# Latent attention's rotary, query and key projections: two matmuls per k tile instead of three, with a copy and an add per output tile

## The chip, the cores and the metric

The kernel runs on one core of a Trainium2 chip. The metric is the device time of one execution in microseconds (us). Three runs of the kernel before gave 2391.81, 2391.85 and 2393.09 us, median 2391.85. The engines of the core are TensorE (PE in the rows, its weight loads PEld), VectorE (DVE), ScalarE (ACT), GpSimd (POOL) and SyncE (SP), which issues the DMAs. They run side by side and meet only at semaphores.

## The reference

Two layers of a streaming encoder over 256 tokens, each with a token mixer, a cross attention and a gated convolution FFN. The change touches only the mixer of layer 0, multi-head latent attention:

```python
def _mla(h, cos, sin, w_down, q_norm, w_uq, kv_norm, w_ukv, w_o):
    down = h @ w_down
    c_q = _rmsnorm(down[..., :Q_LORA], q_norm)
    c_kv = _rmsnorm(down[..., Q_LORA:Q_LORA + KV_LORA], kv_norm)
    k_rope = _apply_rope(down[..., Q_LORA + KV_LORA:], cos, sin)
    q = (c_q @ w_uq).reshape(b, s, MLA_HEADS, NOPE_DIM + ROPE_DIM)
    q_rope = _apply_rope(q[..., NOPE_DIM:], cos[:, :, None], sin[:, :, None]).transpose(0, 2, 1, 3)
    kv = (c_kv @ w_ukv).reshape(b, s, MLA_HEADS, NOPE_DIM + V_DIM)
    ...
        sc = (jnp.einsum('bhqd,bhkd->bhqk', qn, k_nope)
              + jnp.einsum('bhqd,bkd->bhqk', qr, k_rope)).astype(jnp.float32) * scale
        p = jax.nn.softmax(jnp.where(allowed, sc, -jnp.inf), axis=-1).astype(v.dtype)
        return jnp.einsum('bhqk,bhkd->bhqd', p, v)
```

There are 16 heads of 128 and a latent width (LORA) of 512. All inputs and weights are float32.

## The kernel before, in words

**Split operands.** Activations lie with features on the 128 partitions and the 256 tokens in the free dimension. For accuracy every weight and every operand is kept as two reduced-precision parts, high and low. A product is then w_hi·a_hi + w_hi·a_lo + w_lo·a_hi. Operand tiles hold both parts side by side, 256 columns of a_hi and 256 of a_lo.

**The weight stream.** All weights come in 802 units of 128x1024 floats through a ring of four buffers (w_raw). SyncE issues the DMA. ScalarE writes w_hi (`split`, L469) three units ahead of TensorE, and VectorE writes w_lo = w_raw − w_hi (L846). The ring's slot is free again when TensorE has used the unit that lay in it (`chunks_done`) and VectorE has split it.

**Two forms of a unit on TensorE** (`unit`, argument `parts`). With `parts=2` a k tile takes one matmul of 512 columns (L1309: w_hi against a_hi and a_lo together, into the two halves of a bank) and one of 256 columns (L1316: w_lo against a_hi, into the first half). The bank then holds two halves that have to be added: ScalarE copies the second half to `low` (`take_low`, L476) and VectorE adds it to the first half, into `tot` (`take_sum`, L851). `low` and `tot` have two buffers each; `low_copied` and `tile_summed` count the tiles of the whole program, so a copy of tile t waits until tile t−2 has been summed. With `parts=1` a k tile takes three matmuls of 256 columns, all into the first half (L1311, L1312, L1316), and the consumer reads the bank directly (`whole`). `in_one_part` says which phases of the plan are in one part and so don't count in the tile numbers.

**The latent attention stage.** `mla_stage(p)` runs for the eight pairs of heads: p = 0 (no attention beside it), p = 1, and p = 2 to 7 in a hardware loop of two stages. On TensorE a stage is: the rotary unit r (one output tile of 4 k tiles, bank 7, or 4 at p = 0); the scores of the first head of the pair before (`mla_scores`, L1378 to L1383, bank 4); the query unit q (two output tiles); the rotation of the rotary tile (`rot`, L1411); the transposes of the first head's probabilities (`transpose_probs`, L1391, bank 5); the scores of the second head; the key unit k (two tiles); the first head's value product (`mla_values`, L1400, L1401); the transposes of the second head's probabilities; the value unit v, tokens on the partitions (`token_unit`, L1331 to L1333); and the second head's value product.

VectorE in a stage: split of unit v0+3; row maxima of the first head (`row_tops`, L919, L922); the r tile times the norm's 1/rms into rope_a (L862); split; normalising of the first head's probabilities (`normalise`, L927, L930); split; q tile 0 times 1/rms; row maxima of the second head; q tile 1; the rotation's three operations (`rotate`, L978, L979, L982); normalising of the second head; split; and then the k tiles, v, and the low parts of the heads' outputs. ScalarE in a stage: four splits, the two exponentials (L520), the copies of the transposed probabilities (L526) and of the heads' outputs (L530). Every engine follows its own written order; nothing is reordered at run time. At p = 0 and p = 1 ScalarE and VectorE also split tiles of the memory input (L487, L868), and GpSimd sums squares of the memory (L404 to L410).

Of the kernel before, what the change touches and what calls it, by code (L numbers as in the profile page):

```python
# [33 lines left out]
P = 128  # L34
# [21 lines left out]
def in_one_part(phase):  # L56


    return phase[:4] not in ("memk", "gate") and phase[:2] not in ("wo", "up", "sq", "sk") and \
        (phase[:3] != "out" or phase[-2:] == "_3")  # L60
# [105 lines left out]
def build(nc, stream, x_in, mem_in, pos_in, cols_in, mats_in, masks_in, out):  # L166
# [3 lines left out]
    with ctx:  # L170
# [64 lines left out]
        sq = sb("sq", [P, TOK])  # L235
# [224 lines left out]
        def _(a):  # L460
# [67 lines left out]
            def head_hi(o, dst, bank, at=HERE):  # L528
                a.wait_ge(pv_done, at.head(o + 1))
                nc.scalar.activation(dst, banks[bank][:, 0:TOK], ACT.Copy).then_inc(o_hi, 1)  # L530
# [57 lines left out]
            def mla_stage(p, at, attend):  # L588
# [6 lines left out]
                def early_memory(i):  # L595

                    if at is HERE:
                        for k in EARLY_MEMORY.get((p, i), ()):
                            mem_hi(0, k)
                split(v0 + AHEAD, at)  # L600
                early_memory(0)
                split(v0 + 1 + AHEAD, at)
                early_memory(1)
                if p == 0:
                    root("ckv", rstd_kv)
                if attend:
                    exps(s, SEGS, SOFT, 4, at)
                split(v0 + 2 + AHEAD, at)
                early_memory(2)
# [5 lines left out]
                if attend:  # L615
                    head_hi(s, head_dst(s, at), 6, at)
                    copy_pt(s + 1, 3 * P, 5, at)
                if attend:
# [220 lines left out]
        def _(dve):  # L839
# [191 lines left out]
            def mla_stage(p, at, attend):  # L1031
# [14 lines left out]
                if attend:  # L1046
                    row_tops(s, SEGS, SOFT, 4, at)
                    times_rstd(rope_a, whole(f"r{p}", 0, 0, 7, at), rstd_q).then_inc(rope_in, 1)
                split(v0 + 1 + AHEAD, at)
                early_memory(1)  # L1050
                if p == 0:
                    dve.wait_ge(kr_zero, 1)
                    rotate(0, [(slice(0, ROPE), kr_sb[0:ROPE, 0, :]), (slice(ROPE, P), kr_sb[ROPE:P, 1, :])], 5)
                    find_rstd("ckv", rstd_kv, 6, D_MODEL / LORA)
                    times_rstd(rope_a, whole("r0", 0, 0, 4), rstd_q).then_inc(rope_in, 1)
                if attend:
                    normalise(s, SEGS, at)
                split(v0 + 2 + AHEAD, at)
                early_memory(2)
                times_rstd(q_sb[:, e, 0, :], whole(f"q{p}", 0, 0, qb, at), rstd_q).then_inc(scaled, 1)  # L1060
                if attend:
                    row_tops(s + 1, SEGS, SOFT, 4, at)
                times_rstd(q_sb[:, e, 1, :], whole(f"q{p}", 0, 1, qb + 1, at), rstd_q).then_inc(scaled, 1)
                rotate(p + 1, [(ALL, qr_sb[:, e, :])], 7, at)
# [7 lines left out]
                for j in range(2):  # L1072
                    times_rstd(k_sb[:, e, j, :], whole(f"k{p}", 0, j, kb + j, at), rstd_kv).then_inc(scaled, 1)
                store_v(lambda t: v_sb[:, e, t, :], qb, 2 * HEAD_DIM, rstd_kv, f"v{p}", 0, at)
# [216 lines left out]
        def _(pe):  # L1291
# [121 lines left out]
            def mla_stage(p, at, attend):  # L1413
# [10 lines left out]
                if p == 0:  # L1424
                    pe.wait_ge(op_lo, OP0["cq"] + LT)
                unit(v0, latents, P, lambda j: 7 if p else 4, from_cq, True, True, free_r, at, 1)
                if attend:
# [4 lines left out]
                def free_q(j):  # L1432
                    if p:
                        pe.wait_ge(scaled, at.scaled(4 * p + j - 1))
                    elif j == 1:
                        pe.wait_ge(mean_ready, NORM["cq"] + 1)
                unit(v0 + 1, latents, 2 * P, lambda j: qb + j, from_cq, True, True, free_q, at, 1)
                if p == 0:
# [13 lines left out]
                if p == 0:  # L1452
                    pe.wait_ge(op_lo, OP0["ckv"] + LT)
                unit(v0 + 2, latents, 2 * P, lambda j: kb + j, from_ckv, True, True, free_k, at, 1)
                if p == 0:
# [378 lines left out]
```

## Time and profile before

| | |
|---|---|
| median of 3 runs | 2391.85 us |
| profiled execution | 2391.88 us, span 2389.7 us |
| granted TensorE clock, mean | 0.996 of full |
| PE busy (modelled) | 2357.6 us (99%), 14608 matmuls |
| DVE busy | 1679.2 us (70%) |
| ACT busy | 1234.0 us (52%) |
| chain that ended last | PE 93%, DVE 6%, ACT 1% |
| DMA | 432.42 MB, mean 181 GB/s |

The span is the time between the first and the last recorded instruction of the profiled execution. Busy time of matmuls is modelled, since they overlap; the distance from the start of one matmul to the start of the next tells more. An entry "[0.65 <-DVE attn L930]" behind a row is idle time of that engine before the instruction, and what ended it. The latent attention stages lie between 62 and 200 us of the span; p = 1 starts its scores at 88.98 us, p = 2 at 106.95, p = 3 at 123.33, then 138.86, 154.39, 169.91 and 185.45 us.

### The profile page before, as it was taken

How to read it: one execution, taken by the hardware profiler on the slowest of the kernel's cores; microseconds unless marked ns; L12 is line 12 of the kernel's file. 1: busy time of each engine (PE TensorE's matmuls, PEld its weight loads, DVE VectorE, ACT ScalarE, POOL GpSimd, SP SyncE). 2: the span in 40 equal slices, each digit the busy share in tenths (PEclk: the TensorE clock that was granted, in tenths of full speed). 3: DMA queues.
4: the chain of work that ended last, by engine and by line, in shares of the span. 5: the costliest groups of instructions: out<-in, count | busy, mean ns of one | idle time of the engine just before them, and what ended most of it. 6: DMA issues, size and time to landing. Idle time of an engine off the chain costs nothing.

```text
span 2389.7 us, 41908 instructions
## 1 busy us (share of the span) xinstructions
PE 2357.6 (99%) x14608; PEld 2107.5 (88%) x14608; DVE 1679.2 (70%) x2474; ACT 1234.0 (52%) x1860; POOL 300.7 (13%) x305
## 2 busy tenths in 40 slices
PE   9899999999999999999999999999999999999997
PEld 8799898888888888889899998889888888888897
DVE  8876678777877875555755556778778778775544
ACT  5445455655555654444555445455556556564442
POOL 7500225000000000111320000315000000001110
PEclk9999999999999999999999999999999999999999
DMA  7444554555555656555554445545555555556553
GB/s 260 145 137 162 187 176 156 193 189 184 192 187 183 194 191 204 190 189 185 177 177 164 163 164 170 191 160 174 188 184 192 189 180 195 192 180 197 187 187 122
DMA packets 122071, 432.42 MB, mean 181 GB/s; under 512 B 13424, under 2 KB 17776, under 8 KB 121968
## 3 DMA queue, kind: packets, MB, share of 16 engines
q1 hardware_dynamic: 118992, 423.94, 53.3%
q0 software_dynamic: 1440, 5.24, 0.7%
q10 hardware_dynamic: 1536, 1.80, 0.2%
q8 instruction: 72, 1.18, 0.2%
q14 instruction: 31, 0.25, 0.0%
HBM read 428.83 MB, written 2.10 MB: 180 GB/s over the span
## 4 chain that ended last, share of the span: by engine, by line
PE 93%; DVE 6%; ACT 1%; issue 0%; DMA 0%; DVEq 0%; SPq 0%; ACTq 0%
PE bank L1309 49%; PE bank L1316 28%; PE bank L1311 3%; PE bank L1312 3%; DVE w_lo L846 2%; PE bank L1331 2%; PE bank L1333 2%; PE bank L1332 2%; DVE h L868 1%; PE bank L1400 1%; ACT w_hi L469 0%; PE bank L1401 0%; PE bank L1391 0%; PE bank L1381 0%; DVE x L903 0%; PE bank L1491 0%
## 5 line engine op out<-in xcount | busy, mean ns | idle before, releaser
L846 DVE TENSOR_TENSOR w_lo<-w_raw,w_hi 128x1024 fp32r<-128x1024 f32 x802 | 1004.5, 1255 | 533.1 <-ACT w_hi L469 531.7
L469 ACT ACTIVATE w_hi<-w_raw 128x1024 fp32r<-128x1024 f32 x802 | 845.6, 1058 | 751.1 <-PE bank L1316 675.4
L1309 PE MATMUL bank<-h,w_hi 128*128 128x512 f32 x3392 | 1047.5, 396 | 3.2 <-DVE h L868 1.9
L1316 PEld LDWEIGHTS bank<-h,w_lo 128*128 128x128 f32 x3664 | 661.5, 188 | 138.8
L1316 PE MATMUL bank<-h,w_lo 128*128 128x256 f32 x3664 | 701.0, 279 | 0.0
L1309 PEld LDWEIGHTS bank<-h,w_hi 128*128 128x128 f32 x3392 | 525.9, 189 | 16.0 <-DVE h L868 2.1
L1309 PE MATMUL bank<-act,w_hi 128*128 128x512 f32 x1632 | 513.2, 396 | 0.0
L1316 PEld LDWEIGHTS bank<-act,w_lo 128*128 128x128 f32 x2272 | 403.9, 189 | 72.5
L1316 PE MATMUL bank<-act,w_lo 128*128 128x256 f32 x2272 | 443.5, 280 | 0.0
L1309 PEld LDWEIGHTS bank<-act,w_hi 128*128 128x128 f32 x1632 | 248.4, 189 | 0.1
L1311 PE MATMUL bank<-act,w_hi 128*128 128x256 f32 x640 | 168.9, 288 | 0.4 <-DVE attn L862 0.4
L1312 PE MATMUL bank<-act,w_hi 128*128 128x256 f32 x640 | 166.6, 284 | 0.0
L406 POOL TENSOR_TENSOR sq<-x 128x256 f32<-128x256 f32 x101 | 117.6, 1165 | 359.5 <-DVE x L903 354.6
L773 ACT ACTIVATE act<-tmp 128x256 f32 (+1 forms) x88 | 36.8, 418 | 180.7 <-DVE tmp L1224 180.7
L404 POOL TENSOR_TENSOR acc<-x 128x256 f32<-128x256 f32 x7 | 4.3, 614 | 994.1 <-DVE x L903 990.4
L763 ACT ACTIVATE tmp<-tmp,cols 128x256 f32<-128x256 f32 x176 | 104.5, 594 | 46.2 <-DVE tmp L862 46.1
L1311 PEld LDWEIGHTS bank<-act,w_hi 128*128 128x128 f32 x640 | 123.7, 193 | 2.3 <-issue 0.6
L1312 PEld LDWEIGHTS bank<-act,w_hi 128*128 128x128 f32 x640 | 123.7, 193 | 0.1
L408 POOL TENSOR_TENSOR acc<-acc,sq 128x256 f32<-128x256 f32 x126 | 118.6, 941 | 9.9
L851 DVE TENSOR_TENSOR tot<-low,bank 128x256 f32<-128x256 f32 x272 | 112.3, 413 | 0.1
L1215 DVE SCALAR_TENSOR_TENSOR tmp<-tmp,cols 128x256 f32<-128x256 f32 x176 | 85.3, 485 | 23.9 <-DVE tmp L1212 1.6
L476 ACT ACTIVATE low<-bank 128x256 f32<-128x256 f32 x272 | 97.9, 365 | 0.0
(153 smaller groups left out, 1943.7 us busy)
## 6 DMA issues: line engine op xcount, KB each, us to landing
w_raw<-stream SPq DMA_DIRECT2D x802, 512.0 KB, 3.3
tmp<-mem_in POOLq DMA_DIRECT2D x10, 512.0 KB, 4.8
out<-attn SPq DMA_DIRECT2D x5, 256.0 KB, 2.7
x<-x_in SPq DMA_DIRECT2D x4, 256.0 KB, 5.3
x<-x_in SPq DMA_DIRECT2D x2, 512.0 KB, 8.5
out<-attn ACTq DMA_DIRECT2D x3, 256.0 KB, 2.2
cols<-cols_in ACTq DMA_DIRECT2D x1, 420.5 KB, 5.1
mats<-mats_in ACTq DMA_DIRECT2D x1, 320.0 KB, 5.8
```

The lines of the kernel that those rows point to most:

```text
L406: step(nc.gpsimd.tensor_tensor(sq[:, :], tile, tile, ALU.mult))
L408: step(nc.gpsimd.tensor_tensor(acc[:, :], acc[:, :], sq[:, :], ALU.add))
L469: nc.scalar.activation(w_hi[:, s, :], w_raw[:, s, :], ACT.Copy).then_inc(hi_split, 1)
L476: nc.scalar.activation(low[:, t % 2, :], banks[bank][:, TOK:2 * TOK], ACT.Copy).then_inc(low_copied, 1)
L763: nc.scalar.activation(conv[:, j % 2, :], u_ext[:, j % 2, 2:TOK + 2], ACT.Identity, scale=conv_col(2, 4 * g + j + is_up * FT, it), bias=co ...
L846: nc.vector.tensor_tensor(w_lo[:, s, :], w_raw[:, s, :], w_hi[:, s, :], ALU.subtract).then_inc(lo_split, 1)
L851: nc.vector.tensor_tensor(tot[:, t % 2, :], low[:, t % 2, :], banks[bank][:, 0:TOK], ALU.add).then_inc(tile_summed, 1)
L1215: nc.vector.scalar_tensor_tensor(conv[:, j % 2, :], u_ext[:, j % 2, 0:TOK], conv_col(0, c, it), conv[:, j % 2, :], ALU.mult, ALU.add).then ...
L1309: mm(bank[:, :], w_hi[:, s, c:c + P], a, start=first and i == 0, stop=False)
L1311: mm(bank[:, 0:TOK], w_hi[:, s, c:c + P], a[:, 0:TOK], start=first and i == 0, stop=False)
L1312: mm(bank[:, 0:TOK], w_hi[:, s, c:c + P], a[:, TOK:2 * TOK], start=False, stop=False)
L1316: ins = mm(bank[:, 0:TOK], w_lo[:, s, c:c + P], a[:, 0:TOK], start=False, stop=last and i == len(ks) - 1)
```

## The change

The r, q and k units of the eight stages go from `parts=1` to `parts=2`. Their five output tiles a stage (r, two of q, two of k) are now counted in the plan, copied by ScalarE (`take_low`) and added by VectorE (`take_sum`) before the multiplication with 1/rms, which reads `tot` instead of the bank. The key rotary unit (krope) and the v unit stay as they are.

```diff
 def in_one_part(phase):
-    return phase[:4] not in ("memk", "gate") and phase[:2] not in ("wo", "up", "sq", "sk") and \
+    return phase[:4] not in ("memk", "gate") and (phase[0] not in "rqk" or phase == "krope") and phase[:2] not in ("wo", "up", "sq", "sk") and \
         (phase[:3] != "out" or phase[-2:] == "_3")
...
# ScalarE, mla_stage
                 split(v0 + AHEAD, at)
                 early_memory(0)
+                take_low(PLAN[f"r{p}"][2], 7 if p else 4, chunk_of(f"r{p}", 0, 0), at)
                 split(v0 + 1 + AHEAD, at)
...
                 if attend:
                     exps(s, SEGS, SOFT, 4, at)
+                for j in range(2):
+                    take_low(PLAN[f"q{p}"][2] + j, qb + j, chunk_of(f"q{p}", 0, j), at)
                 split(v0 + 2 + AHEAD, at)
...
                 if attend:
                     head_hi(s, head_dst(s, at), 6, at)
+                for j in range(2):
+                    take_low(PLAN[f"k{p}"][2] + j, kb + j, chunk_of(f"k{p}", 0, j), at)
+                if attend:
                     copy_pt(s + 1, 3 * P, 5, at)
...
# VectorE, mla_stage
-                    times_rstd(rope_a, whole(f"r{p}", 0, 0, 7, at), rstd_q).then_inc(rope_in, 1)
+                    times_rstd(rope_a, take_sum(PLAN[f"r{p}"][2], 7, at), rstd_q).then_inc(rope_in, 1)
...
-                    times_rstd(rope_a, whole("r0", 0, 0, 4), rstd_q).then_inc(rope_in, 1)
+                    times_rstd(rope_a, take_sum(PLAN["r0"][2], 4), rstd_q).then_inc(rope_in, 1)
...
-                times_rstd(q_sb[:, e, 0, :], whole(f"q{p}", 0, 0, qb, at), rstd_q).then_inc(scaled, 1)
+                times_rstd(q_sb[:, e, 0, :], take_sum(PLAN[f"q{p}"][2], qb, at), rstd_q).then_inc(scaled, 1)
...
-                times_rstd(q_sb[:, e, 1, :], whole(f"q{p}", 0, 1, qb + 1, at), rstd_q).then_inc(scaled, 1)
+                times_rstd(q_sb[:, e, 1, :], take_sum(PLAN[f"q{p}"][2] + 1, qb + 1, at), rstd_q).then_inc(scaled, 1)
...
-                    times_rstd(k_sb[:, e, j, :], whole(f"k{p}", 0, j, kb + j, at), rstd_kv).then_inc(scaled, 1)
+                    times_rstd(k_sb[:, e, j, :], take_sum(PLAN[f"k{p}"][2] + j, kb + j, at), rstd_kv).then_inc(scaled, 1)
...
# TensorE, mla_stage
-                unit(v0, latents, P, lambda j: 7 if p else 4, from_cq, True, True, free_r, at, 1)
+                unit(v0, latents, P, lambda j: 7 if p else 4, from_cq, True, True, free_r, at)
...
-                unit(v0 + 1, latents, 2 * P, lambda j: qb + j, from_cq, True, True, free_q, at, 1)
+                unit(v0 + 1, latents, 2 * P, lambda j: qb + j, from_cq, True, True, free_q, at)
...
-                unit(v0 + 2, latents, 2 * P, lambda j: kb + j, from_ckv, True, True, free_k, at, 1)
+                unit(v0 + 2, latents, 2 * P, lambda j: kb + j, from_ckv, True, True, free_k, at)
```

Some lines have new numbers in the changed program: L846 is L852 there, L851 is L857, L862 is L868, L919 is L925, L922 is L928, L927 is L933, L930 is L936, L978 is L984. The names starting with attn are pieces of one buffer (q, k, v, rotary and probability tiles).

ScalarE at p = 0, from the split of unit v0+3 to the memory tile, before:

```order
L469 ACTIVATE w_hi<-w_raw 128x1024 x2
L482 ACTIVATE attn_49<-attn_49 128x258
L484 ACTIVATE attn_49<-attn_49 128x258
L469 ACTIVATE w_hi<-w_raw 128x1024
L487 ACTIVATE h<-tmp,cols 128x256
```

and now:

```order
L469 ACTIVATE w_hi<-w_raw 128x1024
L476 ACTIVATE low<-bank4 128x256
L469 ACTIVATE w_hi<-w_raw 128x1024
L482 ACTIVATE attn_49<-attn_49 128x258
L484 ACTIVATE attn_49<-attn_49 128x258
L476 ACTIVATE low<-bank0 128x256
L476 ACTIVATE low<-bank1 128x256
L469 ACTIVATE w_hi<-w_raw 128x1024
L487 ACTIVATE h<-tmp,cols 128x256
```

The copy of the r tile (bank 4) stands between the first two splits, and both q copies stand ahead of the third split. The one of bank 1 is the third counted tile of the program, so it also waits until VectorE has summed the first (the r tile).

VectorE at p = 1 (later stages have the same order without the memory tile, L868), from the r tile of bank 7 to the split behind the first head's normalising, before:

```order
L862 TENSOR_TENSOR attn_49<-bank7,attn_49 128x256
L846 TENSOR_TENSOR w_lo<-w_raw,w_hi 128x1024
L868 SCALAR_TENSOR_TENSOR h<-tmp,cols,h 128x256
L927 RECIPROCAL small<-small 128x2
L930 TENSOR_SCALAR attn_49<-attn_49,small 128x128
L930 TENSOR_SCALAR attn_49<-attn_49,small 128x256
L846 TENSOR_TENSOR w_lo<-w_raw,w_hi 128x1024
```

and now:

```order
L857 TENSOR_TENSOR tot<-low,bank7 128x256
L868 TENSOR_TENSOR attn_49<-tot,attn_49 128x256
L852 TENSOR_TENSOR w_lo<-w_raw,w_hi 128x1024
L874 SCALAR_TENSOR_TENSOR h<-tmp,cols,h 128x256
L933 RECIPROCAL small<-small 128x2
L936 TENSOR_SCALAR attn_49<-attn_49,small 128x128
L936 TENSOR_SCALAR attn_49<-attn_49,small 128x256
L852 TENSOR_TENSOR w_lo<-w_raw,w_hi 128x1024
```

One add stands ahead of the normalising of the first head's probabilities, with everything else in its old order.

VectorE in the same stage, from q tile 0 (bank 2) to the second head's normalising, before:

```order
L862 TENSOR_TENSOR attn_49<-bank2,attn_49 128x256
L919 TENSOR_REDUCE small<-bank4 128x1 x2
L922 TENSOR_SCALAR small<-small 128x2
L862 TENSOR_TENSOR attn_49<-bank3,attn_49 128x256
L978 TENSOR_TENSOR attn_49<-attn_49 128x256
L979 TENSOR_TENSOR attn_49<-bank7,attn_49 128x256
L982 TENSOR_TENSOR attn_49<-attn_49 128x256
L927 RECIPROCAL small<-small 128x2
```

and now:

```order
L857 TENSOR_TENSOR tot<-low,bank2 128x256
L868 TENSOR_TENSOR attn_49<-tot,attn_49 128x256
L925 TENSOR_REDUCE small<-bank4 128x1 x2
L928 TENSOR_SCALAR small<-small 128x2
L857 TENSOR_TENSOR tot<-low,bank3 128x256
L868 TENSOR_TENSOR attn_49<-tot,attn_49 128x256
L984 TENSOR_TENSOR attn_49<-attn_49 128x256
L985 TENSOR_TENSOR attn_49<-bank7,attn_49 128x256
L988 TENSOR_TENSOR attn_49<-attn_49 128x256
L933 RECIPROCAL small<-small 128x2
```

Two adds, one for each query tile, stand ahead of the second head's normalising.

## Rows read from the trace of the kernel before

**Rows 1.** Busy time by stretch (start:end, length, PE, PEld, DVE, ACT, POOL, clock, DMA).

```profile
83.30:86.00 2.70, 2.67 (x12) 2.70 (x13) 2.67 (x6) 0.00 (x0) 0.00 (x0) 0.50 0.55 185
...
87.50:106.95 19.45, 17.42 (x135) 16.31 (x134) 17.49 (x35) 10.41 (x22) 10.89 (x13) 1.00 0.51 169
106.95:123.33 16.38, 15.93 (x122) 14.81 (x121) 13.50 (x28) 7.39 (x17) 12.98 (x14) 1.00 0.42 139
123.33:138.86 15.53, 15.53 (x122) 14.90 (x121) 11.98 (x28) 7.33 (x17) 0.00 (x0) 1.00 0.43 137
```

**Rows 2.** TensorE's waits between 60 and 205 us (total, times, longest).

```profile
PE bank L1391 <- DVE attn L930: 2.4, 3, 1.4
PE bank L1331 <- DVE attn L862: 1.6, 1, 1.6
```

**Rows 3.** Timeline of TensorE, stage p = 4 (start, duration, instruction).

```profile
143.26 0.59 PE L1411 MATMUL bank<-attn,mats 128*128 128x256 f32 x2
143.69 0.49 PE L1391 MATMUL bank<-mats,attn 128*128 128x128 f32 x3
149.07 0.52 PE L1391 MATMUL bank<-mats,attn 128*128 128x128 f32 x3
```

**Rows 4.** Timeline of VectorE, stage p = 4.

```profile
141.28 0.42 DVE L862 TENSOR_TENSOR attn<-bank,attn 128x256 f32<-128x256 f32 x1
...
142.95 0.55 DVE L930 TENSOR_SCALAR attn<-attn,small 128x128 f32<-128x128 f32 x2
144.55 1.23 DVE L846 TENSOR_TENSOR w_lo<-w_raw,w_hi 128x1024 fp32r<-128x1024 f32 x1 [1.05 <-ACT w_hi L469]
148.44 0.55 DVE L930 TENSOR_SCALAR attn<-attn,small 128x128 f32<-128x128 f32 x2
```

**Rows 5.** Timeline of ScalarE, stage p = 4.

```profile
143.46 1.06 ACT L469 ACTIVATE w_hi<-w_raw 128x1024 fp32r<-128x1024 f32 x1 [1.10 <-PE bank L1316]
...
149.58 0.36 ACT L530 ACTIVATE act<-bank 128x256 f32 x1
149.85 0.48 ACT L526 ACTIVATE attn<-bank 128x384 f32<-128x384 f32 x1
```

**Rows 6.** Timeline of TensorE, a narrow tile of 4 k tiles (p = 0).

```profile
65.17 0.28 PE L1311 MATMUL bank<-act,w_hi 128*128 128x256 f32 x1
...
66.61 0.28 PE L1311 MATMUL bank<-act,w_hi 128*128 128x256 f32 x1
```

**Rows 7.** Timeline of TensorE, a wide tile of 4 k tiles (layer 1).

```profile
1401.36 1.09 PE L1309 MATMUL bank<-h,w_hi 128*128 128x512 f32 x4
...
1402.77 1.09 PE L1309 MATMUL bank<-h,w_hi 128*128 128x512 f32 x4
```

**Rows 8.** Timeline of VectorE, an add and its multiplication (layer 1).

```profile
1429.20 0.42 DVE L851 TENSOR_TENSOR tot<-low,bank 128x256 f32<-128x256 f32 x1
1429.65 0.43 DVE L862 TENSOR_TENSOR attn<-tot,rstd_x 128x256 f32<-128x256 f32 x1
```

**Rows 9.** Timelines of VectorE and TensorE, stage p = 0.

```profile
80.48 0.42 DVE L862 TENSOR_TENSOR attn<-bank,attn 128x256 f32<-128x256 f32 x1
80.82 1.29 DVE L846 TENSOR_TENSOR w_lo<-w_raw,w_hi 128x1024 fp32r<-128x1024 f32 x1
...
82.44 0.74 DVE L862 TENSOR_TENSOR attn<-bank,attn 128x256 f32<-128x256 f32 x2
...
83.33 0.55 PE L1331 MATMUL bank<-w_hi,act 128*128 128x256 f32 x1 [1.60 <-DVE attn L862]
```

**Rows 10.** Timelines of VectorE and TensorE, stages p = 1 and 2.

```profile
99.28 0.82 DVE L978 TENSOR_TENSOR attn<-attn 128x256 f32<-128x256 f32 x1
101.01 0.55 DVE L930 TENSOR_SCALAR attn<-attn,small 128x128 f32<-128x128 f32 x2
...
101.61 0.55 PE L1391 MATMUL bank<-mats,attn 128*128 128x128 f32 x3 [0.65 <-DVE attn L930]
...
112.64 1.34 DVE L846 TENSOR_TENSOR w_lo<-w_raw,w_hi 128x1024 fp32r<-128x1024 f32 x1 [0.33 <-ACT w_hi L469]
```

## The prediction, made before the changed kernel ran

> **What bounds the kernel now.** The page's engine table comes first: TensorE is busy 99% of the span, VectorE 70%, ScalarE 52%, so time that TensorE gains or loses should reach the end almost in full. Then the table by stretch over the attention stages [rows 1]: p = 1 takes 19.45 us and p = 2 16.38, and p = 3, like the four behind it, settles at 15.53 with TensorE busy throughout. Then TensorE's waits there [rows 2]: three for the normalised probabilities, 2.4 us in all, and one of 1.6 us for the query tiles at p = 0. So from p = 3 on TensorE sets the pace and nothing waits in the rows. The timelines show how narrowly. At p = 4 the first head's normalising starts at 142.95 and takes 0.55, so it ends at 143.50; the transposes that need it start at 143.69, right behind the rotation that started at 143.26 [rows 3, 4]. The second normalising ends at 148.44 + 0.55 = 148.99, and its transposes start at 149.07 [rows 3, 4]. Where TensorE really waited, at p = 1, it started 0.05 behind the end of the normalising (101.01 + 0.55 = 101.56, then 101.61) [rows 10]. So the slack is 0.14 us at the first transposes and 0.03 at the second. Work added on VectorE ahead of either has almost no cover, though VectorE is idle for 3.5 us of these 15.5.
>
> **What TensorE gains.** A tile of 4 k tiles takes 66.61 − 65.17 = 1.44 us in the narrow form with 12 matmuls [rows 6], and 1402.77 − 1401.36 = 1.41 in the wide form with 8 [rows 7]. Each of the 40 changed tiles gains 0.03 us, 1.2 us in all: 160 matmuls fall away, but the columns streamed stay the same, 768 per k tile. Per stage: 0.03 at r, 0.06 at q, 0.06 at k.
>
> The Trainium skill says otherwise at first sight: Perfetto Trace Analysis, Identifying the Most-Contended Engine, has the reader judge TensorE by the busy share of its weight loads, not of its matmuls. Weight loads are busy 14.90 of 15.53 us and the change takes away 20 of about 121 in a stage, which by that rule would give some 2.5 us back. The two forms above, measured in this trace, don't bear it out; it is a rival below.
>
> **What VectorE and ScalarE get.** A tile's multiplication starts 0.45 us behind its add (1429.20, 1429.65) [rows 8]. The multiplication was there before, so each tile costs VectorE 0.45 us: one tile ahead of the first normalising, two more ahead of the second. ScalarE gets five copies; a 256-column copy holds it 0.27 us (149.58 to 149.85) [rows 5]. The r copy is hidden: ScalarE does it right behind a split, long before VectorE asks. The q copies are done after the exponentials; that of tile 1 must wait for the end of the q unit, and the third split stands behind it. That split now starts at 143.46 [rows 5], just behind the q unit; it will start 0.27 − 0.06 = 0.21 later. VectorE's split of the same unit follows it directly (1.05 idle before 144.55) [rows 4], so it is 0.21 later too, and VectorE's 0.45 from before are hidden in that idle time.
>
> **A steady stage (p = 3 to 7).** Measured from the start of the first scores. First normalising +0.45, of which 0.14 is slack: the first transposes start 0.31 later (a wait of 0.37, since q is 0.06 shorter). Second normalising: 0.21 from ScalarE and 0.90 for the two q tiles, +1.11, minus 0.03 slack: the second transposes start 1.08 later. TensorE by itself would have been 0.31 − 0.06 = 0.25 later, so it waits 0.83. The k sums (0.90) lie beside the v unit, at whose end VectorE waits anyway, and are not asked for until the next scores. The next r unit gives 0.03 back: 1.05 us a stage for p = 3 to 6, 1.08 for p = 7, which hands over to the memory keys. Together 5.3 us. Bounds: nothing (if the slack were over 1.1) and 1.35 a stage (if none of the 0.45 hides).
>
> **p = 2.** VectorE is idle 0.33 before the split at 112.64, again for ScalarE [rows 10]. So as above: 0.21 + 0.90, no slack (TensorE already waits there), minus 0.03: 1.08.
>
> **p = 1.** VectorE has no idle time between the two normalisings (it also splits memory tiles), and TensorE waits for both, 1.4 us at the longest [rows 2]. All three adds count: 1.35 − 0.03 = 1.32.
>
> **GpSimd beside them.** At p = 1 and 2 GpSimd is busy for 10.89 and 12.98 us, later not at all [rows 1]. There the multiplication L978, whose two inputs lie in SBUF, took 0.82 us [rows 10], against 0.42 for L862 with one input in a bank [rows 4]. The multiplications of r and q now read tot, and so join the first kind. I take half of the difference, 0.2 us, for each on the path: three at p = 1, two at p = 2, 1.0 us in all; bounds 0 and 2.0. The Trainium skill gives such a rule (SBUF — State Buffer, SBUF: two separate sides): an operation of VectorE with two SBUF inputs and one of GpSimd that reads SBUF share a port pair, and one of them blocks for the whole instruction. The two rows agree with it; without the rule as without the rows the sum would be 1.0 us less.
>
> **p = 0.** Here VectorE's chain runs straight through: r tile at 80.48, split at 80.82, q tiles at 82.44, then the v unit at 83.33 after a wait of 1.6 [rows 9]. Now ScalarE's copy of q tile 1 waits for the sum of r (two buffers of low), and the split stands behind that copy. r add at 80.48, done 0.42 + 0.05 later, copy until 80.95 + 0.27, w_hi after 1.06 more, VectorE's split at 82.3 instead of 80.82: +1.5. The two q adds: +0.9. The v unit starts 2.4 later. Behind the longer idle stretch TensorE's clock matters: from 83.30 to 86.00 it was granted 0.50, the 1.2 GHz level, and 12 matmuls took 2.7 us [rows 1] where 12 take 1.44 at full clock [rows 6]. TensorE will idle some 3.6 us before the v unit, and how many of its 24 matmuls run at half clock may grow by up to 12: 0 to 1.2 us. I take 0.5. p = 0: 2.9.
>
> **The sum.** 2.9 + 1.32 + 1.08 + 5.3 + 1.0 = 11.6 us, with all of TensorE's gain already in it. On the profiled execution's 2391.88 (the median of the runs is 2391.85, the same) that is 2403.4 us, 0.48% slower. Nothing behind stage 7 gives it back: TensorE is saturated there, and no other engine feeds it from a clock of its own.
>
> **Rivals.**
> - *Weight loads set TensorE's pace* (not slower). If a load costs a matmul's 0.12 us (1.44 us over 12) whatever its width, each tile gives 0.48 instead of 0.03. The r and q savings (3 tiles) come ahead of ScalarE's third split, so the second transposes move from +1.08 to about +0.2 and the next r takes 0.5 off: about −0.3 a steady stage. With p = 0 at 2.9, p = 1 and 2 at some 1.5 and GpSimd's 1.0, minus 1.5 for the other five, it ends near 2396, within 0.2% of before. It decides if a wide matmul takes less than about 0.16 us; the wide tile shows 1.41 us for four wide and four narrow ones, and the narrow cost 0.12, so wide ones take 0.23 [rows 6, 7]. Chance 5%.
> - *The adds hide from p = 3 on.* TensorE might have more slack at the transposes than the rows show, as their starts are bound by its queue. Then only p = 0 to 2 cost: 2.9 + 1.32 + 1.08 + 1.0, minus five stages' gain of 0.15 each, 5.6 us: 2397.5. Against it: the slack is worked out from rows that repeat to 0.03 us. Chance 8%.
> - *The clock falls in the stages.* Two waits a stage, 0.37 and 0.83, might cost the full clock now and then. At p = 1 TensorE waited up to 1.4 us and again 0.65 and the clock stayed at 1.00 [rows 1, 2, 10]; but there both become longer, 1.9 and 1.7. A stretch of 3 us at half clock costs about 1.5; one at p = 1 gives 2405, one in every stage 2415. Chance of more than one 5%.
> - *The change doesn't do what it says*: no chance to speak of, since the order shows the five adds.
>
> **How the numbers follow.** The forecast with its sizes has 82%: 2403.4. Its own range is 2400 to 2407: the clock at p = 0 (−0.5, +0.7), GpSimd (−1, +1), and 0.3 either way per stage. The 80% range reaches towards the second rival: 2398.5 to 2407. A change under 0.2% (4.8 us) is about what a measurement of this kernel can't tell from none. Slower by more than that: 0.82 + 0.05 + most of the 8% = 0.92. Within it: 0.07. Faster by more than it: 0.01.
>
> **What would show it.** In the profile after: TensorE's waits on the normalising twice in each of the stages p = 1 to 7, about 0.4 and 0.8 us from p = 3 on; stages of 16.6 us instead of 15.5; the v unit at p = 0 starting near 85.7; VectorE's multiplications of tot 0.45 behind their adds; 14448 matmuls. The prediction is wrong if the stages stay at 15.5 (then the slack was misread), if they shorten (then weight loads count), or if the wide tiles there take other than 1.41 us.

## The result and the profile after

The changed kernel takes 2405.91 us (median of 5 runs, 2402.91 to 2406.51) against 2391.85 (5 runs, 2390.26 to 2393.09): a ratio of 1.0053, 95% interval 1.0043 to 1.0064. (The ratio is estimated from all the runs; the two medians alone are 14.1 us or 0.59% apart.) The forecast was 2403.4 us, with a range of 2398.5 to 2407. The profiled execution is one of the shorter ones, 2402.92 us with a span of 2401.1, 11.4 more than before; the rows below account for those 11.4. The page, part 1, and TensorE's waits:

```profile
span 2401.1 us, 41732 instructions
...
PE 2361.1 (98%) x14448; PEld 2100.8 (87%) x14448; DVE 1695.6 (71%) x2514; ACT 1245.5 (52%) x1900; POOL 300.9 (13%) x305
```

```profile
PE bank L1397 <- DVE attn L936: 9.4, 13, 2.4
...
PE bank L1337 <- DVE attn L868: 3.5, 1, 3.5
```

160 matmuls are gone and the span is longer. The transposes (L1397, before L1391) now wait 13 times for the normalising, 9.4 us in all (once at p = 1, twice in each later stage), where they waited 3 times and 2.4 us [rows 2]; the v unit of p = 0 waits 3.5 us instead of 1.6 [rows 2, 9].

Busy time by stretch, first scores to first scores, for p = 1 to 7 (columns as in [rows 1]):

```profile
91.36:110.96 19.60, 17.24 (x103) 14.93 (x102) 18.00 (x36) 10.48 (x26) 10.24 (x12) 0.91 0.45 138
110.96:129.13 18.17, 15.77 (x103) 13.78 (x101) 17.21 (x36) 8.86 (x22) 13.85 (x15) 1.00 0.43 142
129.13:145.80 16.67, 15.74 (x102) 13.78 (x101) 14.01 (x33) 8.69 (x22) 0.00 (x0) 1.00 0.38 126
...
195.76:213.81 18.05, 17.13 (x111) 14.99 (x110) 15.14 (x34) 9.87 (x24) 0.00 (x0) 1.00 0.35 117
```

Against 17.97, 16.38, 15.53 and, for p = 7, 16.91 us before. (The row of p = 1 in [rows 1] begins at 87.50; its first scores start at 88.98, which gives the 17.97.) In a steady stage (p = 3 to 6) VectorE is busy 2 us more and still idle for 2.7; nevertheless the stage is 1.13 us longer. The busy share doesn't say why, the timelines do. TensorE, stage p = 3:

```profile
129.13 0.38 PE L1384 MATMUL bank<-attn 128*128 128x128 f32 x2
...
133.43 0.59 PE L1417 MATMUL bank<-attn,mats 128*128 128x256 f32 x2
134.27 0.55 PE L1397 MATMUL bank<-mats,attn 128*128 128x128 f32 x3 [0.24 <-DVE attn L936]
...
140.47 0.55 PE L1397 MATMUL bank<-mats,attn 128*128 128x128 f32 x3 [0.68 <-DVE attn L936]
143.75 0.59 PE L1406 MATMUL bank<-attn 128*128 128x256 f32 x2
...
145.80 0.38 PE L1384 MATMUL bank<-attn 128*128 128x128 f32 x2
```

and VectorE in the same stage:

```profile
131.53 0.42 DVE L857 TENSOR_TENSOR tot<-low,bank 128x256 f32<-128x256 f32 x1
131.99 0.42 DVE L868 TENSOR_TENSOR attn<-tot,attn 128x256 f32<-128x256 f32 x1
...
133.66 0.55 DVE L936 TENSOR_SCALAR attn<-attn,small 128x128 f32<-128x128 f32 x2
135.07 1.22 DVE L852 TENSOR_TENSOR w_lo<-w_raw,w_hi 128x1024 fp32r<-128x1024 f32 x1 [0.86 <-ACT w_hi L469]
136.21 0.41 DVE L857 TENSOR_TENSOR tot<-low,bank 128x256 f32<-128x256 f32 x1
136.66 0.42 DVE L868 TENSOR_TENSOR attn<-tot,attn 128x256 f32<-128x256 f32 x1
...
137.75 0.42 DVE L857 TENSOR_TENSOR tot<-low,bank 128x256 f32<-128x256 f32 x1
138.20 0.43 DVE L868 TENSOR_TENSOR attn<-tot,attn 128x256 f32<-128x256 f32 x1
...
139.87 0.55 DVE L936 TENSOR_SCALAR attn<-attn,small 128x128 f32<-128x128 f32 x2
```

Measured from the first scores (129.13), the first normalising ends at 133.66 + 0.55 − 129.13 = 5.08 (before 143.50 − 138.86 = 4.64) and the second at 11.29 (before 10.13) [rows 4]. The transposes start 0.06 and 0.05 behind these ends, the sign that they wait. The idle entries (0.24, 0.68) show less than the real waits, since they count from the modelled end of the matmul ahead; the starts are the measure (the first transposes start 0.84 behind the rotation, before 0.43 [rows 3]). The third split still has 0.86 us of idle time ahead of it, which is what hides the r add from the second normalising.

### The profile page after: what moved, and what is told of

It reads as the page before. It is cut to its first block, busy times and chain, and to the rows that moved or that the text cites. A ratio compares the mean times of both kernels' runs of the same rounds, so it can differ in the third digit from the quotient of the medians.

```text
span 2401.1 us, 41732 instructions
## 1 busy us (share of the span) xinstructions
PE 2361.1 (98%) x14448; PEld 2100.8 (87%) x14448; DVE 1695.6 (71%) x2514; ACT 1245.5 (52%) x1900; POOL 300.9 (13%) x305
## 4 chain that ended last, share of the span: by engine, by line
PE 92%; DVE 6%; ACT 1%; issue 1%; DMA 1%; DVEq 0%; SPq 0%; ACTq 0%
PE bank L1315 49%; PE bank L1322 27%; PE bank L1317 3%; PE bank L1318 3%; PE bank L1337 2%; PE bank L1339 2%; PE bank L1338 2%; DVE w_lo L852 2%; DVE h L874 1%; ACT w_hi L469 1%; PE bank L1406 1%; DMA w_raw<-stream 1%; PE bank L1397 0%; PE bank L1407 0%; DVE tot L857 0%
## 5 line engine op out<-in xcount | busy, mean ns | idle before, releaser
L852 DVE TENSOR_TENSOR w_lo<-w_raw,w_hi 128x1024 fp32r<-128x1024 f32 x802 | 1004.5, 1255 | 530.3 <-ACT w_hi L469 528.8
L1315 PE MATMUL bank<-act,w_hi 128*128 128x512 f32 x1792 | 560.3, 398 | 0.4 <-DVE attn L868 0.4
L1315 PEld LDWEIGHTS bank<-act,w_hi 128*128 128x128 f32 x1792 | 277.1, 190 | 6.2 <-issue 0.9
L857 DVE TENSOR_TENSOR tot<-low,bank 128x256 f32<-128x256 f32 x312 | 128.9, 413 | 0.2
L1317 PE MATMUL bank<-act,w_hi 128*128 128x256 f32 x480 | 125.9, 284 | 0.0
L1318 PE MATMUL bank<-act,w_hi 128*128 128x256 f32 x480 | 125.5, 283 | 0.0
L476 ACT ACTIVATE low<-bank 128x256 f32<-128x256 f32 x312 | 112.1, 366 | 8.6 <-PE bank L1322 5.1
L1318 PEld LDWEIGHTS bank<-act,w_hi 128*128 128x128 f32 x480 | 92.1, 192 | 0.1
L1317 PEld LDWEIGHTS bank<-act,w_hi 128*128 128x128 f32 x480 | 92.1, 192 | 0.1
```

What stands on the lines that cost most here:

```text
L476: nc.scalar.activation(low[:, t % 2, :], banks[bank][:, TOK:2 * TOK], ACT.Copy).then_inc(low_copied, 1)
L852: nc.vector.tensor_tensor(w_lo[:, s, :], w_raw[:, s, :], w_hi[:, s, :], ALU.subtract).then_inc(lo_split, 1)
L857: nc.vector.tensor_tensor(tot[:, t % 2, :], low[:, t % 2, :], banks[bank][:, 0:TOK], ALU.add).then_inc(tile_summed, 1)
L1315: mm(bank[:, :], w_hi[:, s, c:c + P], a, start=first and i == 0, stop=False)
L1317: mm(bank[:, 0:TOK], w_hi[:, s, c:c + P], a[:, 0:TOK], start=first and i == 0, stop=False)
L1318: mm(bank[:, 0:TOK], w_hi[:, s, c:c + P], a[:, TOK:2 * TOK], start=False, stop=False)
```

## The experiments

Steady stages below are read between first scores, as above. Each ratio is to the kernel before on the same chip.

**The changed kernel again.** No edit.

> The changed kernel once more. Its five runs fell at 2402.9 (twice) and 2405.9 to 2406.5 (three times), with spans of 2401.1 and 2404.1 to 2404.7. Theory: the extra 3 us are TensorE's clock. It is granted half speed behind the wait at p = 0, and p = 1 has a wait of 2.36 us; a run in which the clock falls again there loses some 3 us. Expected: runs again at both levels; if the profile is of the longer kind, stages p = 3 to 7 are 16.66 us as before and the extra is in 80 to 110 us with a granted clock under 1. Rival: the stages' waits themselves vary (then p = 3 to 7 would differ from 16.66).

Measured: 2404.65 us (2402.52 to 2405.26), ratio 1.0053 (1.0039 to 1.0067). The profile is of a span of 2402.9. Its stages p = 3 to 7 are those of the first profile within 0.02 us, as expected. The expectation placed the extra time wrongly, though: stage 7 begins within 0.1 us of the first profile, and 1.6 us are lost at 1157 us, at the start of layer 1 (the work between 1157.51 and 1162.77 us, 5.26 us, took 3.70 in the first profile, 1157.40 to 1161.10). There TensorE waits the same 1.88 us for an operand in both. Its timeline in the first profile:

```profile
1157.40 1.19 PE L1315 MATMUL bank<-h,w_hi 128*128 128x512 f32 x4 [1.88 <-DVE h L874]
```

and the six microseconds around it, as a stretch (columns as in [rows 1]):

```profile
1156.00:1162.00 6.00, 4.60 (x26) 4.08 (x27) 3.36 (x4) 1.73 (x2) 2.39 (x4) 1.00 0.52 172
```

In this run's profile, TensorE's timeline and the stretch:

```profile
1157.51 1.76 PE L1315 MATMUL bank<-h,w_hi 128*128 128x512 f32 x4 [1.88 <-DVE h L874]
```

```profile
1156.00:1162.00 6.00, 4.49 (x17) 3.82 (x18) 3.12 (x3) 0.78 (x1) 1.89 (x3) 0.72 0.49 175
```

With the same wait the clock stayed at 1.00 (2.4 GHz) in one execution and had a mean of 0.72 in the other, part of the stretch at the 1.2 GHz level. So part of the spread between runs is the clock at places that the change doesn't touch. This place shows it in 6 of the 14 traces of this case, with the changed r, q and k units and without their sums alike.

A second such place is the v unit of p = 0. In the run without sums (the next one), TensorE waited 1.60 us for it, as in the kernel before:

```profile
83.72 0.55 PE L1331 MATMUL bank<-w_hi,act 128*128 128x256 f32 x1 [1.60 <-DVE attn L862]
...
90.83 0.38 PE L1378 MATMUL bank<-attn 128*128 128x128 f32 x2
```

From there to the first scores it took 7.11 us, in the kernel before 88.98 − 83.33 = 5.65 [rows 9]. Over all traces this stretch takes 5.65 to 7.11 us, and a longer wait ahead of it doesn't go with a longer stretch: behind 3.53 us it took 5.70 in the run with sums and narrow matmuls and 6.84 in the new order. Together the two places can cost 1.46 + 1.56 = 3.0 us, about as much as the two levels of the changed kernel's runs lie apart. That they make this distance is an estimate: no execution with a span of 2404 was profiled.

**Wide matmuls without copies and adds** (the w_hi·a_lo product of these tiles is left out):

```diff
-unit(v0, latents, P, ..., from_cq, True, True, free_r, at, 1)      # q, k alike
+unit(v0, latents, P, ..., from_cq, True, True, free_r, at)
 times_rstd(rope_a, whole(f"r{p}", 0, 0, 7, at), rstd_q)            # as before the change
```

> Wide matmuls for r, q and k, but no copies and adds: the consumers read the first half of the bank, so the product of w_hi and a_lo is left out of these five tiles a stage. 14448 matmuls. Theory (VectorE's adds are the price): waits as before, stages p = 3 to 6 at 15.4 to 15.5 us, total 0.5 to 1.2 us under before, about 2391. Rival (weight loads set TensorE's pace): each stage some 2.5 us shorter, total near 2372. Rival (wide matmuls themselves cost the time): stages near 16.6, total near 2403.

Measured: 2391.46 us, ratio 0.9998 (0.9989 to 1.0007).

```profile
140.75:156.14 15.39, 15.39 (x103) 13.77 (x102) 12.00 (x28) 7.41 (x17) 0.00 (x0) 1.00 0.40 136
```

A stage is 0.14 us shorter (forecast 0.15) with 20 weight loads fewer. Were weight loads the pace, it would be 2.5 us. This is all that the wide form has to give. Beside GpSimd not even that is certain: with no add anywhere, p = 1 took 17.57 us (before 17.97), but p = 2 took 16.96 (before 16.38).

**Copies and adds with narrow matmuls** (the copy takes the first half, so q, k and the rotary part are doubled):

```diff
-nc.scalar.activation(low[:, t % 2, :], banks[bank][:, TOK:2 * TOK], ACT.Copy)
+nc.scalar.activation(low[:, t % 2, :], banks[bank][:, lo:lo + TOK], ACT.Copy)   # lo = 0 for r, q, k
-unit(..., free_r, at)          # q, k alike
+unit(..., free_r, at, 1)
```

> Narrow matmuls as before, with the five copies and five adds a stage; the copy takes the first half of the bank, so q, k and the rotary part come out doubled. 14608 matmuls. Theory: the whole price is here. The second normalising moves by 0.27 (copy ahead of the third split) + 0.90 (two adds), so stages p = 3 to 6 are 16.7 to 16.8 us, the v unit of p = 0 waits some 3.5 us, and the total is that of the changed kernel or up to 1 us more: 2403 to 2407. Rival (wide form costs): back at 2392.

Measured: 2405.71 us, ratio 1.0060 (1.0046 to 1.0074); stage p = 4 is 16.80.

```profile
146.39:163.19 16.80, 15.96 (x123) 14.84 (x122) 13.96 (x33) 8.99 (x22) 0.00 (x0) 1.00 0.36 125
```

The whole price stands here, with TensorE's matmuls as before. The last two runs part a steady stage cleanly: −0.14 us by the form, +1.27 by the sums, together the 1.13 of the change.

**Only k wide**:

```diff
 # in_one_part: r and q stay in one part; their take_low and take_sum are taken out
-unit(v0 + 2, latents, 2 * P, ..., from_ckv, True, True, free_k, at, 1)
+unit(v0 + 2, latents, 2 * P, ..., from_ckv, True, True, free_k, at)
```

> Only the k units wide, with their two copies and adds; r and q as before. Theory: the k sums lie beside the v unit and are off the path, so no new wait: stages p = 3 to 6 at 15.45 to 15.53 us, total 2391 to 2392, same as before within 0.05%. Rival (every add costs, wherever it stands): two fifths of 14 us, near 2397.5.

Measured: 2391.70 us, ratio 1.0001 (0.9992 to 1.0010). Stages p = 3, 5 and 6 take 15.53, 15.52 and 15.53 us, as expected; p = 4 takes 15.61: ScalarE comes to that stage's first split 0.4 us later than before (138.56 instead of 138.15), and the first transposes start 0.13 us later. Why ScalarE is late in this one stage stays open. The two adds beside the v unit cost next to nothing; the rival is out.

**Only r wide, only q wide** (edits as for k):

> Only the r units wide, with one copy and one add a stage. Theory: the add moves the first normalising by 0.45, of which 0.14 is slack, so the first transposes and all behind them start 0.31 later; VectorE's idle time before the third split takes up the rest, so the second normalising doesn't move by more. Stages p = 3 to 6: 15.53 + 0.31 - 0.03, 15.8 us. Rival (each add costs its own 0.45 wherever it stands): 16.0. Total 2393.5 to 2396.

> Only the q units wide, with two copies and two adds a stage. Theory: the second normalising moves by 0.2 (copy ahead of the third split) + 0.90, so stages p = 3 to 6 are 15.53 + 1.1 = 16.6 us: nearly all of the change's 1.13, so that r's and q's prices don't add up. The first transposes don't wait from p = 3 on. Rival (prices add up): 1.13 - 0.3 = 0.8, stages of 16.35. Total 2400 to 2404.

Measured: r 2397.08 us, ratio 1.0019 (1.0009 to 1.0028); q 2402.94 us, ratio 1.0042 (1.0025 to 1.0059). A steady stage of each, r first (p = 4, read from the second pair of score matmuls to the same pair of the next stage), then q (p = 5):

```profile
143.50:159.34 15.84, 15.68 (x118) 14.58 (x117) 12.46 (x29) 7.80 (x18) 0.00 (x0) 1.00 0.39 132
```

```profile
160.81:177.52 16.71, 15.65 (x115) 14.44 (x113) 12.73 (x30) 7.79 (x19) 0.00 (x0) 1.00 0.36 126
```

With r alone the stages alternate between 15.80 and 15.84, where 15.8 was expected; with q alone they take 16.71, where 16.6 was. 0.29 (the mean) and 1.18 add up to 1.47, and together with k they cost 1.13: the add of r is paid at the first transposes, but what it delays is hidden in VectorE's idle time before the third split, whose end ScalarE sets. Two delays on one chain don't add where a wait for a third engine stands between them.

The total of r alone lies 1.1 us above what was expected, and p = 1 shows why. There r alone costs 1.67 us (19.64 against 17.97, granted clock 0.91 behind a wait of 2.29 us), q alone 0.91 (18.88, clock 1.00), and the whole change 1.63. At p = 1 too the prices don't add up.

**p = 0 left narrow**:

```diff
-phase == "krope"
+phase in ("krope", "r0", "q0", "k0")      # take_low, take_sum and parts=2 only if p
```

> The changed kernel with stage p = 0 left in the narrow form and without copies and adds. Theory: at p = 0 the copy of q tile 1 waits for the sum of r and the third split waits behind that copy; taking it away gives back what p = 0 lost, 2.4 to 2.9 us (first scores at 88.8 to 89.2 us instead of 91.36), and the stages p = 3 to 7 stay at 16.66. Total 2401 to 2403. Rival (p = 0 costs only through its adds, 0.45 each): 1.4 us back.

**The q copies behind the third split**:

```diff
 # ScalarE, mla_stage
-for j in range(2):
-    take_low(PLAN[f"q{p}"][2] + j, qb + j, chunk_of(f"q{p}", 0, j), at)
 split(v0 + 2 + AHEAD, at)
+for j in range(2):
+    take_low(PLAN[f"q{p}"][2] + j, qb + j, chunk_of(f"q{p}", 0, j), at)
```

> The changed kernel with ScalarE's two q copies behind the third split instead of ahead of it. Theory: this takes away ScalarE's part. Steady stages lose 0.25 us (16.66 to 16.4); at p = 0 the third split no longer waits for the sum of r, so that the v unit starts 1.0 to 1.4 us earlier (85.4 to 84.0 to 84.4). Total 2 to 3 us under the changed kernel, 2402 to 2403.5. Rival (the split's time doesn't matter, VectorE is the only limit): stages stay at 16.66.

Measured: p = 0 narrow 2400.88 us, ratio 1.0034 (1.0021 to 1.0048); copies late 2401.62 us, ratio 1.0038 (1.0023 to 1.0052). Both medians lie a little under the expected totals (by 0.1 and 0.4 us). Their intervals and the change's overlap, so the rows decide. From the rotation that opens p = 0 to the first scores of p = 1 it takes 71.85 to 88.98 = 17.13 us before and 71.58 to 91.36 = 19.78 after; with p = 0 narrow it is 72.45 to 89.74, in TensorE's timeline

```profile
72.45 1.22 PE L1418 MATMUL bank<-attn,mats 128*128 128x256 f32 x2 [3.66 <-DVE attn L869]
...
83.93 0.35 PE L1338 MATMUL bank<-w_hi,act 128*128 128x256 f32 x1 [1.60 <-DVE attn L869]
...
89.74 0.39 PE L1385 MATMUL bank<-attn 128*128 128x128 f32 x2
```

or 17.29, so 2.5 of the 2.65 us come back (2.4 to 2.9 expected, 1.4 by the rival), with the v unit's wait at 1.60 again. With the copies late, TensorE:

```profile
71.93 1.22 PE L1417 MATMUL bank<-attn,mats 128*128 128x256 f32 x2 [3.76 <-DVE attn L868]
...
84.71 0.36 PE L1337 MATMUL bank<-w_hi,act 128*128 128x256 f32 x1 [2.44 <-DVE attn L868]
```

the v unit starts 12.78 us behind that rotation instead of 13.85: the split's wait for the sum of r was 1.07 us of it. In the steady stages

```profile
160.88:177.18 16.30, 15.72 (x102) 13.76 (x101) 14.10 (x33) 8.61 (x22) 0.00 (x0) 1.00 0.35 129
```

0.35 us come back, where 0.25 was expected. VectorE's third split starts 5.59 us behind the first scores here, 5.94 with the copies ahead of it and 5.69 in the kernel before. So the place of ScalarE's copies costs 0.35, and the other 0.10 are what the wide form gives by then: the rotation behind the q unit starts 4.30 us behind the first scores instead of 4.40. The sum for a stage is then 0.35 − 0.10 + 0.91 for the two adds of q − 0.03 of slack = 1.13.

**Another order on VectorE**, all sums kept; the same with narrow matmuls and no sums; and with p = 0 narrow:

```diff
 # VectorE, mla_stage
     times_rstd(rope_a, take_sum(PLAN[f"r{p}"][2], 7, at), rstd_q).then_inc(rope_in, 1)
+    normalise(s, SEGS, at)
 split(v0 + 1 + AHEAD, at)
...
-    normalise(s, SEGS, at)
 split(v0 + 2 + AHEAD, at)
+    row_tops(s + 1, SEGS, SOFT, 4, at)
 times_rstd(q_sb[:, e, 0, :], take_sum(...), rstd_q).then_inc(scaled, 1)
-    row_tops(s + 1, SEGS, SOFT, 4, at)
+    normalise(s + 1, SEGS, at)
 times_rstd(q_sb[:, e, 1, :], take_sum(...), rstd_q).then_inc(scaled, 1)
 rotate(p + 1, [(ALL, qr_sb[:, e, :])], 7, at)
-    normalise(s + 1, SEGS, at)
```

> The changed kernel, all matmuls, copies and adds kept; only VectorE's order in a stage is another: the first head's normalising ahead of the second split, the second head's row maxima ahead of q tile 0, and its normalising between the q tiles. Theory: what the adds cost is their place ahead of the two normalisings. With them out of the way no transposes wait from p = 3 on, and these stages fall to TensorE's own 15.4 us (15.39 to 15.6); p = 1 and 2 lose their waits mostly. Total 2391 to 2394. Rival (the work of the adds itself is the cost, VectorE being too slow for a stage): stages stay above 16.2, total above 2399.

> The kernel before with the same new order on VectorE, narrow matmuls and no adds. Theory: stages p = 3 to 7 stay at 15.53, TensorE's own time in the narrow form; p = 1 and 2, where TensorE waited 2.4 us for the normalisings, give back some 2 us. Total 2389 to 2390.5. Rival: splits come later and the next units wait: slower than before.

> The new order on VectorE, wide matmuls with copies and adds in p = 1 to 7, narrow in p = 0. Theory: wide and out of the way: stages p = 3 to 7 at 15.4 to 15.6, p = 0 as before. Total 2388.5 to 2390.5, under both kernels by 1.5 to 3 us, and under the narrow form in this order by up to 1 us. Rival (any add on VectorE ends in a wait elsewhere): no better than 2392.

Measured: wide 2397.32 us, ratio 1.0024 (1.0015 to 1.0033); narrow 2392.61, ratio 1.0002 (0.9993 to 1.0011); p = 0 narrow 2395.16, ratio 1.0014 (1.0005 to 1.0023). All three totals missed the expectation, and all three steady stages met it. A steady stage as a stretch (p = 4 in both), wide in the new order and then narrow in it:

```profile
145.74:161.25 15.51, 15.51 (x103) 13.84 (x102) 13.94 (x34) 8.88 (x22) 0.00 (x0) 1.00 0.42 135
```

```profile
139.72:155.22 15.50, 15.50 (x122) 14.88 (x121) 12.18 (x28) 7.41 (x17) 0.00 (x0) 1.00 0.41 135
```

With all five copies and adds in place, a stage is back at 15.51 us: VectorE does as much work as in the changed kernel (13.94 us against 14.01), and TensorE waits for none of it. With p = 0 narrow it is 15.50. The rival that VectorE is too slow for a stage is out. What was misjudged are p = 1 and 2: wide they take 19.54 and 17.22 us (before 17.97 and 16.38), narrow 18.61 and 16.69, with p = 0 narrow 19.52 and 17.07. In the first of the three p = 0 keeps its price as well (the v unit starts 13.86 us behind the opening rotation), more than the expected total had room for. So the rival of the third run, that the adds end in a wait elsewhere, holds for p = 1 and 2 and is out from p = 3 on. At p = 1 the new order puts two splits and two memory tiles together ahead of the second row maxima, beside GpSimd; TensorE in the narrow version:

```profile
93.76 0.49 PE L1391 MATMUL bank<-mats,attn 128*128 128x128 f32 x3
...
101.56 0.55 PE L1391 MATMUL bank<-mats,attn 128*128 128x128 f32 x3 [2.26 <-DVE attn L930]
...
107.53 0.39 PE L1378 MATMUL bank<-attn 128*128 128x128 f32 x2
```

The first wait (1.4 us before [rows 2]) is gone and a second of 2.26 has come in its place; p = 1 takes 107.53 − 88.92 = 18.61 us, 0.64 more than before.

**Old order at p = 0 and 1, new order and wide from p = 2**:

> The best of both as far as known: p = 0 and p = 1 as before the change (only k of p = 1 wide), and p = 2 to 7 wide with the new order on VectorE. Theory: p = 0 and 1 as in the kernel before; p = 2, beside GpSimd, 0.3 to 0.8 us longer than the 16.38 of before; p = 3 to 6 at 15.50. Total 2391.5 to 2393, the same as before: what TensorE's wide form gives (0.14 a stage at most) is too little to be measured. Rival (the new order itself brings the waits seen at p = 0 and 1 back): 2394 or more.

Measured: 2392.49 us, ratio 1.0000 (0.9991 to 1.0010), as expected.

```profile
139.78:155.28 15.50, 15.50 (x102) 13.83 (x101) 13.93 (x34) 8.88 (x22) 0.00 (x0) 1.00 0.40 135
```

p = 2 gave most of the expected loss: 17.08 us against 16.38, from the same stretch view. Wide matmuls from p = 2 on can be had for nothing, and give nothing that shows. No version here beats the kernel before.

## Why the prediction was right

**The sum.** Predicted +11.6 us on the profiled execution, measured +11.4 (2401.1 − 2389.7). By its terms:

| | predicted | measured |
|---|---|---|
| p = 0 | 2.9 | 2.65 |
| p = 1 | 1.32 + 0.6 (GpSimd) | 1.63 |
| p = 2 | 1.08 + 0.4 (GpSimd) | 1.79 |
| p = 3 to 6, each | 1.05 | 1.14, 1.13, 1.13, 1.11 |
| p = 7 | 1.08 | 1.14 |

These add up to 11.7; ahead of p = 0 the profile of after is 0.3 us shorter (71.58 against 71.85 at the opening rotation).

The total hides errors that cancel: p = 0 and p = 1 cost 0.5 us less than predicted, p = 2 to 7 cost 0.7 more. That the sum came out within 0.2 us is in part luck.

Between the medians the change cost 14.1 us, 2.5 more than forecast: three of the five runs were longer than the profiled one. The prediction had no term for this spread, and its range covered it. The repeat gave 13.0 us between the medians.

**TensorE's gain** (0.15 us a stage): 0.14, shown by the run without sums. That weight loads don't set the pace is shown by the same run. The section of the Trainium skill that the prediction names there (Perfetto Trace Analysis, Identifying the Most-Contended Engine) gives the busy share of weight loads as one of two measures of TensorE's headroom, beside the matmul work against the peak. That a time could be worked out from it was the prediction's own reading.

**The slack**, the term on which the sign hung, was right at the first transposes (0.14 us). Its test is r alone: 15.80 and 15.84 us against 15.8 worked out from it. The 0.03 at the second ones is too small for these runs to test. In the changed kernel the first transposes moved by 5.14 − 4.83 = 0.31 (134.27 − 129.13, against 143.69 − 138.86), just as worked out.

**ScalarE's share** was mis-sized by a little: 0.21 us worked out, 0.25 measured (135.07 − 129.13 = 5.94, before 5.69). The copy of q tile 1 starts 0.28 behind the rotation, where the split used to start 0.20 behind it:

```profile
133.71 0.38 ACT L476 ACTIVATE low<-bank 128x256 f32<-128x256 f32 x1 [0.88 <-PE bank L1322]
133.99 1.05 ACT L469 ACTIVATE w_hi<-w_raw 128x1024 fp32r<-128x1024 f32 x1
```

That is half of the 0.08 us by which a stage is longer than predicted. The other half lies behind the second transposes, from which it takes 5.33 us to the next scores (140.47 to 145.80), before 5.32 (149.07 to 154.39), where 0.03 less was worked out. The transposes and the v unit behind them take 3.28 us to the value product (143.75 above), before 3.23:

```profile
152.30 0.60 PE L1400 MATMUL bank<-attn 128*128 128x256 f32 x2
```

**p = 1 and GpSimd.** This step of the prediction was wrong, and its error is small only because the parts offset each other. It had 1.32 us for three adds and 0.6 for held multiplications at p = 1; of the 1.63 measured, 0.36 are the clock (below), which leaves 1.27. VectorE at p = 1, before and then after:

```profile
92.06 1.55 DVE L846 TENSOR_TENSOR w_lo<-w_raw,w_hi 128x1024 fp32r<-128x1024 f32 x1
...
94.59 0.70 DVE L930 TENSOR_SCALAR attn<-attn,small 128x128 f32<-128x128 f32 x2
```

```profile
94.58 0.63 DVE L868 TENSOR_TENSOR attn<-tot,attn 128x256 f32<-128x256 f32 x1
95.14 1.76 DVE L852 TENSOR_TENSOR w_lo<-w_raw,w_hi 128x1024 fp32r<-128x1024 f32 x1
...
97.76 0.82 DVE L936 TENSOR_SCALAR attn<-attn,small 128x128 f32<-128x128 f32 x2
...
103.37 0.42 DVE L984 TENSOR_TENSOR attn<-attn 128x256 f32<-128x256 f32 x1
```

The first transposes start 0.90 us later than before (7.27 behind the first scores, before 6.37): the add takes 0.45, and the rest is r's multiplication (0.63, not 0.42), a split of 1.76 instead of 1.55 and a normalising of 0.82 instead of 0.70. From the first normalising's end to the second's it is only 0.40 more, though two adds stand there: the rotation's multiplication, 0.82 us beside GpSimd before [rows 10], takes 0.42 now that it comes later. One of the three multiplications of tot was held, not all in part. At p = 2 the stage cost 0.71 us more than the 1.08 of the adds; none of it lies in the multiplications of r and q (0.44, 0.42 and 0.45 us), while a split of 1.63 became 1.75, one of 1.34 also 1.75, and the rotation's multiplication went from 0.70 to 0.95. So beside GpSimd the price was −0.05 us at p = 1 and 0.71 at p = 2, 0.66 in all against 1.0 predicted. What a busy GpSimd takes falls on whatever of VectorE's work stands beside it, new or old, and work that moves out of its way gives time back.

**The clock.** That it falls at one place was a rival, priced at 1.5 us for p = 1. It did fall there: the stretch of p = 1 has 0.91, behind a wait of 2.36 us. It cost about 0.36 us, not 1.5, and came with one longer wait at p = 1, where two were predicted. VectorE's and then TensorE's timeline:

```profile
104.69 0.55 DVE L936 TENSOR_SCALAR attn<-attn,small 128x128 f32<-128x128 f32 x2
```

```profile
105.65 0.49 PE L1397 MATMUL bank<-mats,attn 128*128 128x128 f32 x3
```

The second normalising ended at 105.24, and TensorE, slowed, came to its transposes at 105.65 instead of 105.29. The rest of what the slow clock took lies in time in which it would have waited for that normalising.

At p = 0, TensorE's timeline of after has

```profile
71.58 0.87 PE L1417 MATMUL bank<-attn,mats 128*128 128x256 f32 x2 [3.76 <-DVE attn L868]
...
85.43 0.55 PE L1337 MATMUL bank<-w_hi,act 128*128 128x256 f32 x1 [3.52 <-DVE attn L868]
```

The v unit starts 13.85 us behind the opening rotation, before 83.33 − 71.85 = 11.48 [rows 9]: 2.37 later, where 2.4 was worked out. The first scores are 2.65 later: the v unit and the k tile behind it took 5.93 us instead of 5.65. The prediction allowed 0.5 us for this, because the wait grows and the clock would fall for longer. That reason is not borne out: the same stretch takes 5.65 to 7.11 us from trace to trace behind the same wait of 1.60 (see the changed kernel run again). The 0.28 measured here lies within that spread and can't be called a price of the change.

## What to carry to other kernels

Work added to an engine that is idle for a good part of the time still costs its full time, less the slack, if it stands ahead of something that the saturated engine needs next; read the slack at that handover from the two timelines, not from the busy share. Taking away a third of a tile's matmuls (12 to 8) gave little here, where the columns streamed stay the same: 0.14 us of 15.5 a stage. And before a cost on a chain is added to another, look for a wait on a third engine between them, which hides the first.

## What was not expected of the hardware

A wait of 1.88 us at the same instruction left the clock at 1.00 in one execution and at a mean of 0.72 over 6 us in the next; it cost 1.6 us. At p = 1 the length of the wait alone doesn't decide either. Behind 1.4 us the clock stayed full [rows 1]. Behind 2.26 us (new order, narrow) it stayed full for the whole stage too, while behind 2.15 us (new order, p = 0 narrow) the stage's mean was 0.91. Behind 2.36 its mean was 0.71 in the three microseconds from 98 us of the changed kernel's profile:

```profile
98.00:101.00 3.00, 2.37 (x11) 2.13 (x12) 3.00 (x5) 0.49 (x1) 2.76 (x4) 0.71 0.57 173
```
